# Computing an FFN's gate and up with the weights stationary, and moving the weight remainders to VectorE

**Profiler page.** The page is one execution under the profiler, slowest core; times in us unless marked ns, Lnnn a source line. Parts: engine busy times, 40 slices in busy tenths (PEclk is TensorE's granted clock), DMA queues, the critical chain, the costliest instruction groups (busy, mean ns, idle before and its releaser), DMA issues.

```text
span 333.7 us, 3956 instructions; the slowest of 8 cores (330.8 to 333.7 us)
## 1 busy us (share of the span) xinstructions
PE 308.8 (93%) x1505; PEld 248.4 (74%) x1505; DVE 198.0 (59%) x256; ACT 162.3 (49%) x245; POOL 45.7 (14%) x73
## 2 busy tenths in 40 slices
PE   5799998699469999599999999999999999999996
PEld 5578886598427688488888888888888888888884
DVE  0585867999978845656553635454444545454423
ACT  1497686754259854247535353443435253434410
POOL 1001414267502236400000000000000000000000
PEclk9999999799959999699999999999999999999999
DMA  5999993332230333313946365554546364550003
GB/s 82 347 326 325 354 325 140 130 102 69 87 122 2 126 130 126 126 20 119 340 154 233 144 202 177 177 200 152 227 134 234 140 217 158 191 188 0 2 1 126
DMA packets 8947, 53.83 MB, mean 161 GB/s; under 512 B 1120, under 2 KB 1248, under 8 KB 3040
## 3 DMA queue, kind: packets, MB, share of 16 engines
q1 hardware_dynamic: 8928, 53.58, 46.6%
HBM read 52.52 MB, written 1.05 MB: 161 GB/s over the span
## 4 chain that ended last, share of the span: by engine, by line
PE 77%; DVE 10%; POOL 4%; ACT 3%; DMA 3%; SPq 1%; issue 1%; ACTq 0%; DVEq 0%
PE bank L158 24%; PE bank L160 23%; PE bank L159 23%; POOL weights_low L1397 3%; DVE neg_max L1169 3%; DMA x_then_y<-in_x 3%; DVE conv_sum L1209 2%; PE bank L389 2%; DVE probs L1163 2%; PE bank L652 1%; DVE row_max L1168 1%; ACT probs L891 1%; SPq L352 1%; ACT probs L894 1%; PE bank L573 1%
## 5 line engine op out<-in xcount | busy, mean ns | idle before, releaser
L1073 DVE TENSOR_TENSOR weights_low<-weights_raw,weights_high 128x2048 fp32r<-128x2048 f32 x38 | 87.2, 2296 | 63.9 <-ACT weights_high L778 63.9
L778 ACT ACTIVATE weights_high<-weights_raw 128x2048 fp32r<-128x2048 f32 x44 | 84.0, 1912 | 34.3 <-PE bank L160 33.8
L158 PE MATMUL bank<-weights_high,y_high 128*128 128x512 f32 x176 | 71.6, 407 | 3.6 <-POOL weights_low L1397 3.6
L159 PE MATMUL bank<-weights_low,y_high 128*128 128x512 f32 x176 | 70.4, 400 | 0.0
L160 PE MATMUL bank<-weights_high,y_low 128*128 128x512 f32 x176 | 70.4, 400 | 0.0
L158 PEld LDWEIGHTS bank<-weights_high,y_high 128*128 128x128 f32 x176 | 33.5, 191 | 11.7 <-POOL weights_low L1397 4.0
L160 PEld LDWEIGHTS bank<-weights_high,y_low 128*128 128x128 f32 x176 | 33.6, 191 | 8.3
L159 PEld LDWEIGHTS bank<-weights_low,y_high 128*128 128x128 f32 x176 | 33.6, 191 | 7.6
L158 PE MATMUL bank<-weights_high,hid_high 128*128 128x512 f32 x88 | 35.7, 405 | 0.0
L160 PE MATMUL bank<-weights_high,hid_low 128*128 128x512 f32 x88 | 34.7, 395 | 0.0
L159 PE MATMUL bank<-weights_low,hid_high 128*128 128x512 f32 x88 | 34.7, 394 | 0.0
(11 more groups left out here) (200 smaller groups left out, 463.8 us busy)
## 6 DMA issues: line engine op xcount, KB each, us to landing
weights_raw<-in_pieces SPq DMA_DIRECT2D x45, 1024.0 KB, 5.0
mask<-in_masks SPq DMA_DIRECT2D x1, 1536.0 KB, 18.1
weights_raw<-in_pieces SPq DMA_DIRECT2D x4, 256.0 KB, 8.4
mem_rows<-in_mem SPq DMA_DIRECT2D x2, 512.0 KB, 15.0
out<-x_then_y SPq DMA_DIRECT2D x4, 256.0 KB, 2.0
x_then_y<-in_x SPq DMA_DIRECT2D x2, 256.0 KB, 6.5
x_then_y<-in_x SPq DMA_DIRECT2D x1, 512.0 KB, 8.5
halo_rows<-in_x SPq DMA_DIRECT2D x1, 512.0 KB, 10.2
```

Of the source, the lines that this page charges most:

```text
L158: pe.matmul(out, sh, mh, start=start, stop=False)
L159: pe.matmul(out, sh, ml, start=False, stop=False)
L778: act.activation(weights(m.wh, i), m.raw[:, i % RAW_SLOTS, :], ACT.Copy).then_inc(s.high_ready, 1)
L1073: dve.tensor_tensor(weights(m.wl, i), m.raw[:, i % RAW_SLOTS, :], weights(m.wh, i), ALU.subtract).then_inc(s.low_ready, 1)
```

**Old kernel.**

| | us |
|---|---|
| median of 3 runs (lowest, highest) | 336.86 (336.66, 337.32) |
| span of the profiled execution, slowest core (5) | 333.7 |
| spans of the eight cores | 330.8 to 333.7 |
| TensorE busy | 308.8 |
| VectorE / ScalarE / GpSimd busy | 198.0 / 162.3 / 45.7 |

**Computes.**

```python
xn = rms_norm(x, norm_mix); mem_n = rms_norm(mem, norm_mem)
q_a, k_a, v_a, c_h, c_b, c_c, q_m = split(xn @ w_in)         # 8 window heads, 2 kv heads, conv, 4 memory heads
a = window attention of 128 keys back, QK-norm, ALiBi, one sink per head
c = c_b * (conv of width 3 over c_c * c_h)
m = attention of 4 heads over 256 memory tokens
y = x + concat(rms_norm(a), rms_norm(c), rms_norm(m)) @ w_out
out = y + (silu(rms_norm(y) @ w_gate) * (rms_norm(y) @ w_up)) @ w_down   # hidden width 2816
```

**Modification.**

- `gate_up` now keeps the weights stationary (128 x 128) and moves both tiles of `y` (256 columns). Gate and up have banks of their own (`G{p}`, `U{p}`), each with two halves of 128 channels; a pair is 96 matmuls of 256 columns.
- The result has channels on the partitions: `turn_hidden` goes. rstd is now per column, so a row `yB` is made: VectorE writes two diagonals, TensorE multiplies them by ones (`y_rstd_row`), ScalarE copies the row to SBUF. VectorE scales gate (`scale_gate`), ScalarE does silu in place, VectorE scales up and multiplies (`hidden`); `high_hidden` and `low_hidden` are one instruction each of 512 columns.
- `y` is turned by halves, across both tiles (`turn_y(t, b)`): a-halves earlier, `out_mem(1, 0)` ahead of `out_attn(1, 1)`. The gain is applied by the split itself, straight from the bank, in four instructions of 128 columns on each of ScalarE and VectorE.
- The six GpSimd remainders move into VectorE's queue; `low_ready` alone is counted.
- The order of the weight pieces and the loads on SP is the same.

```diff
-POOL_SPLIT = (7, 8, 9, 10, 13, 14)
...
-            if i in POOL_SPLIT:
-                engine.wait_ge(s.pool_low_ready, POOL_SPLIT.index(i) + 1)
-            else:
-                engine.wait_ge(s.low_ready, lows_after(i))
+            engine.wait_ge(s.low_ready, highs_after(i))
...
+                def turn_y(t, b):
+                    U[f"mem{t}{b}"].wait_read(pe)
+                    use = U[f"y{t}{'ab'[b]}"]
+                    use.wait_free(pe)
+                    turn(use, 4 * b, m.y[:, t, :])
+                def gate_up(p, half, which, k):
                     i = gu_piece(p, half)
-                    wait_split(pe, i)
-                    use = U[f"gu{p}{t}"]
-                    if p == 0:
-                        pe.wait_ge(s.turned_low, turned(f"y{t}{'ab'[half]}"))
-                    if half == 0:
+                    use = U[f"{which}{p}"]
+                    if which == "G" and k == 0:
+                        wait_split(pe, i)
+                    if half == 0 and k == 0:
                         use.wait_free(pe)
                     for c in range(4):
-                        at = slice(c * BANK, (c + 1) * BANK)
-                        done = three_passes(pe, use[:, :], m.yh[:, 4 * half + c, own(t)], m.yl[:, 4 * half + c, own(t)],
-                                            weights(m.wh, i)[:, at], weights(m.wl, i)[:, at],
-                                            half == 0 and c == 0, half == 1 and c == 3)
-                    if half == 1:
+                        if p == 0 and which == "G" and k == 0:
+                            pe.wait_ge(s.yl_ready, 4 * SPLIT_Y.index("y1" + "ab"[half]) + c + 1)
+                        at = c * BANK + 2 * P * "GU".index(which) + k * P
+                        done = three_passes(pe, use[:, k * TOK:(k + 1) * TOK], weights(m.wh, i)[:, at:at + P], weights(m.wl, i)[:, at:at + P],
+                                            m.yh[:, 4 * half + c, :], m.yl[:, 4 * half + c, :],
+                                            half == 0 and k == 0 and c == 0, half == 1 and k == 1 and c == 3)
+                    if half == 1 and k == 1:
                         done.then_inc(use.filled, 1)
-                    elif t == T - 1:
+                    elif half == 0 and which == "U" and k == 1:
                         done.then_inc(s.piece_used, 1)
-                def turn_hidden(p, t):
-                    U[f"gu{p}{t}"].wait_read(pe)
-                    use = U[f"hT{p}{t}"]
+                def y_rstd_row():
+                    pe.wait_ge(s.ydiag_ready, 1)
+                    use = U["ry"]
                     use.wait_free(pe)
-                    for c in range(2):
-                        last = pe.transpose(use[:, c * P:(c + 1) * P], m.hid[:, t, c * P:(c + 1) * P], m.ident[:, :])
+                    for t in range(T):
+                        last = pe.matmul(use[:, own(t)], m.ones[:, :], m.ydiag[:, t, :], start=True, stop=True)
                     last.then_inc(use.filled, 1)
...
-                    U[f"hT{p}{t}"].wait_read(pe)
+                    pe.wait_ge(s.hl_ready, p + 1)
                     for n in range(2):
                         use = U[f"d{t}{n}"]
                         if p == 0:
-                            use.wait_free(pe)
+                            pe.wait_ge(s.yl_ready, 4 * len(SPLIT_Y))
                         for c in range(2):
...
-                out_mem(0)
+                out_mem(0, 0)
+                out_mem(0, 1)
                 mean_squares("mem1", (6, 7), MEAN_C, (1,))
+                out_mem(1, 0)
                 out_attn(1, 1)
-                turn_y(0)
-                out_mem(1)
-                gate_up(0, 0, 0)
-                turn_y(1)
-                gate_up(0, 0, 1)
-                gate_up(0, 1, 0)
-                gate_up(0, 1, 1)
+                turn_y(0, 0)
+                turn_y(1, 0)
+                out_mem(1, 1)
+                turn_y(0, 1)
+                gate_up(0, 0, "G", 0)
+                gate_up(0, 0, "G", 1)
+                turn_y(1, 1)
+                gate_up(0, 0, "U", 0)
+                gate_up(0, 0, "U", 1)
+                gate_up(0, 1, "G", 0)
+                gate_up(0, 1, "G", 1)
+                y_rstd_row()
+                gate_up(0, 1, "U", 0)
+                gate_up(0, 1, "U", 1)
                 for p in range(1, PAIRS):
                     for half in range(2):
-                        for t in range(T):
-                            gate_up(p, t, half)
-                        if p == 1 and half == 0:
-                            for t in range(T):
-                                turn_hidden(0, t)
+                        for which in "GU":
+                            for k in range(2):
+                                gate_up(p, half, which, k)
                     for t in range(T):
                         down(p - 1, t)
-                        turn_hidden(p, t)
...
+                def high_y(name):
+                    use, b, t = U[name], "ab".index(name[-1]), int(name[1])
                     use.wait_full(act)
+                    for k in range(4):
+                        last = act.activation(m.yh[:, 4 * b + k, own(t)], use[:, k * P:(k + 1) * P], ACT.Copy,
+                                              scale=gain(G_FFN, 4 * b + k))
+                    last.then_inc(s.yh_ready, 1)
+                def take_y_row():
+                    use = U["ry"]
                     use.wait_full(act)
+                    act.activation(m.yB, use[:, 0:TOK], ACT.Copy).then_inc(use.emptied, 1)
+                def silu(p):
+                    U[f"G{p}"].wait_read(act)
+                    act.activation(m.sg[:, :, :], m.sg[:, :, :], ACT.Silu).then_inc(s.silu_ready, 1)
+                def high_hidden(p):
+                    act.wait_ge(s.hid_ready, p + 1)
+                    if p >= 2:
                         wait_used(act, down_piece(p - 2))
+                    act.activation(m.hh[:, p % 2, :, :], m.hid[:, :, :], ACT.Copy).then_inc(s.hh_ready, 1)
...
-                high_turned(m.yh, "y0a", own(0))
-                high_turned(m.yh, "y0b", own(0))
-                high(15)
-                high_turned(m.yh, "y1a", own(1))
-                high_turned(m.yh, "y1b", own(1))
+                high_y("y0a")
+                high_y("y1a")
+                high_y("y0b")
+                high_y("y1b")
                 def square_y(t):
                     for n in range(2):
                         U[f"mem{t}{n}"].wait_read(act)
                 steps.then_wait(square_y(0))
                 square_y(1).then_inc(s.squared, 1)
                 roots("y")
-                silu(0, 0)
+                high(15)
+                take_y_row()
+                silu(0)
                 high(16)
-                silu(0, 1)
-                high(17)
-                for t in range(T):
-                    high_hidden(0, t)
-                high(18)
+                high_hidden(0)
                 for p in range(1, PAIRS):
 
-                    for i in ([] if p == 1 else [3 * p + 14, 3 * p + 15]):
+                    for i in range(3 * p + 14, 3 * p + 16):
                         if i < PIECES:
                             high(i)
-                    for t in range(T):
-                        silu(p, t)
+                    silu(p)
                     if 3 * p + 16 < PIECES:
                         high(3 * p + 16)
-                    for t in range(T):
-                        high_hidden(p, t)
+                    high_hidden(p)
...
+                def low_y(name):
+                    use, b, t = U[name], "ab".index(name[-1]), int(name[1])
+                    dve.wait_ge(s.yh_ready, SPLIT_Y.index(name) + 1)
+                    for k in range(4):
+                        dve.scalar_tensor_tensor(out=m.yl[:, 4 * b + k, own(t)], in0=use[:, k * P:(k + 1) * P],
+                                                 scalar=gain(G_FFN, 4 * b + k), in1=m.yh[:, 4 * b + k, own(t)],
+                                                 op0=ALU.mult, op1=ALU.subtract).then_inc(s.yl_ready, 1)
+                def y_diagonals():
+                    dve.wait_ge(s.newton_done, root("y"))
+                    for t in range(T):
+                        last = dve.tensor_scalar(m.ydiag[:, t, :], m.ident[:, :], m.r["y"][:, t:t + 1], None, ALU.mult)
+                    last.then_inc(s.ydiag_ready, 1)
+                def by_token(a):
+                    return a.rearrange("p (c q) -> p c q", c=2)
+                def row():
+                    return m.yB.unsqueeze(1).to_broadcast([P, 2, TOK])
+                def scale_gate(p):
+                    use = U[f"G{p}"]
+                    if p == 0:
+                        U["ry"].wait_read(dve)
+                    use.wait_full(dve)
                     if p:
+                        dve.wait_ge(s.hid_ready, p)
+                    dve.tensor_tensor(m.sg[:, :, :], by_token(use[:, :]), row(), ALU.mult).then_inc(use.emptied, 1)
```

(86 more changed lines are left out.)

43 lines of the change are left out of this document (10 added, 33 removed).

**After the run.** Change in run time: -2.4%.

The changed kernel takes 329.51 us at the median of its five runs, against 336.66 us for the kernel before measured beside it. Two of the five runs, at 343.5 us, had one die at a granted clock of 0.89 to 0.90 and are left out of the ratio; the median of the other three is 328.59 us. The ratio is 0.9762, with an interval of 0.9733 to 0.979: 8.0 us less. The prediction was 329.0 us, with a range of 324.5 to 334.0.

What follows compares the result with a forecast made beforehand. The prediction took TensorE's own work (93% of the span) plus its waits as the bound. Terms -8.0 + 2.3 + 1.2 - 3.2 = -7.7 us took 336.86 to 329.2, rounded to 329.0; range 324.5 to 334.0.

Steps and rivals of the forecast that it cites:

- Part 1: Attention stage: remainders 7 to 10 move to VectorE, removing its standstills beside GpSimd; -8.0 us, bounds -4 to -9.
- The clock at `out_conv`: Low clock after a 4.3 us wait falls on `out_conv`'s dense TensorE work; +2.3 us, bounds 0 to +3.4.
- Part 2: Way into the FFN: earlier entry and no slow matmuls, against a new wait at the row and low clock; +1.2 us.
- The way in: Entry into the FFN: first gate/up matmul at 135.85 against 137.51, after short waits of 0.6 and 1.1 us; -1.65 us.
- The slow dozen: Twelve low-clock matmuls after the FFN's start at 137.51 go, as the short waits should not lower the clock; -2.3 us.
- The wait at the row: TensorE waits at `y_rstd_row` for high 15, remainder 15, then two diagonals; +3.2 us, bounds 1.5 to 4.5; low clock after, +2.0.
- Part 3: FFN gate/up: halved matmuls cost 0.15 us more per pair, dropped transposes save 0.44; pairs 16.95 us, -3.2 us in all.
- A: Rival: no new clock losses at `out_conv` and the row, or they are hidden; 324.9 us, chance 0.12.
- B: Rival: VectorE stays the bound and refills the freed time, attention stage gives -4 or less; 334.5 us, chance 0.14.
- C: Rival: halved gate/up matmuls can't hide their weight loads over long stretches; slower, 344.8 us at 133 ns, chance 0.05.
- D: Rival: VectorE's stalls aren't GpSimd's doing, so removing its work frees nothing; 344.9 us, chance 0.02.
- E: Rival: the parts cancel and nothing measurable changes; 337 us, chance 0.05.

Runs made afterwards that it cites:

- e1: Kernel before with only the six GpSimd remainders moved into VectorE's queue, FFN as before: 324.42 us, ratio 0.9651 to the kernel before.
- e5: Kernel before with `neg_max` as two 128x1 operations of one tensor and a per-partition scalar, remainders still on GpSimd: 331.94 us, ratio 0.9807.
- e3: Changed kernel with VectorE's two diagonals ahead of remainder 15: 323.35 us, ratio 0.9621 to the kernel before.
- e4: Kernel before with each 512-column gate/up matmul cut into two of 256, y still stationary: 337.45 us, ratio 1.0022.
- e7: e3 with two swaps: mem1's mean before remainder 13 on VectorE, high 14 after y0a and y1a on ScalarE: 324.65 us, ratio 0.9587.
- e8: e3 with both the two swaps of e7 and the throwaway matmuls of e6: 324.44 us, ratio 0.9575 to the kernel before.
- e6: e3 with throwaway matmuls (ones by ones) in two TensorE waits of the attention stage: 325.54 us, ratio 0.9609 to the kernel before.

**Why the prediction was right, and where it wasn't.**

The total held: 7.7 us less was forecast and 8.0 measured. Part of that is luck. On the slowest core the forecast adds up to a span of 326.0, and it was 327.6. No term has the 3.6 us by which that core's first maxima came later; 0.5 us less than forecast was gained up to `out_conv`; and the next two distances came out 0.8 and 1.8 us shorter than forecast (38.33 and 195.85), mostly because the clock cost less. The 3.2 us around the span, which I took as unchanged, were never there. In every run whose cores are listed, of both kernels, the time is 1.75 to 1.95 us above the slowest core's span; by that the profiled execution of before took some 335.5 us (an estimate), less than any run of its median.

**Part 1, -8.0 to `out_conv`.** Measured -7.48 between the slowest cores (-6.7 to -7.5 over all), and e1 shows it by itself. The mechanism (standstill of VectorE beside GpSimd's remainders) was right, its rule too narrow (e5). The waits were placed right and sized wrong: 3.71 instead of 3.3 before the memory scores, 1.54 to 2.77 instead of 4.3 before `out_conv`. `neg_max` is never above 0.3 us; `out_conv` starts at 92.04 on core 0 and at 95.97 on core 4, whose first maxima were 3.6 us late.

**The clock at `out_conv`, +2.3.** Over-sized. It cost nothing on four cores, 1.1 to 1.2 us on three and 2.4 on one. The step that failed is "this lasts as before from the end of a long wait". On cores 0 to 3 one low stretch took in all of the memory scores (2.08 us) and window values (1.9 to 2.0 us for each four), where slack hid it; the wait behind them was 1.54 to 1.57 us, and `out_conv` ran at the upper level. On cores 4 to 7 some of that work ran at the upper level, the wait was 2.58 to 2.77 us, and a second low stretch lay on `out_conv`. Why the cores part so isn't shown. Core 0 of the kernel after, to be set against core 4's rows above (scores 1.13 us, 0.63 at 97.53):

```profile
84.82 2.08 PE L533 MATMUL bank<-mem_kT,mem_qT 64*128 64x256 f32 x8 [3.71 <-DVE probs L1169]
...
88.58 1.92 PE L558 MATMUL bank<-probs_turned,proj 128*64 128x512 f32 x4
...
92.04 0.47 PE L154 MATMUL bank<-weights_high,mix_high 128*128 128x512 f32 x1 [1.54 <-DVE mix_low L1242]
...
92.81 0.40 PE L154 MATMUL bank<-weights_high,mix_high 128*128 128x512 f32 x1
```

**Part 2, +1.2.** The way in, -1.65: measured -1.3 where the clock stayed up (36.4 against 37.68), with waits of 0.46 and 0.89 for the 0.6 and 1.1 worked out. The slow dozen behind the entry is gone, as said: its first 24 matmuls and four transposes take 3.28 us (133.53 to 136.81), the upper level's pitch. The wait at the row, +3.2: 2.98, in the order named, and removed by one swap (e3). The clock behind it, +2.0: nothing on five cores, 1.3 to 1.6 us on cores 1, 5 and 7. Core 5 of the kernel after shows it:

```profile
141.85 0.28 PE L154 MATMUL bank<-y_high,weights_high 128*128 128x256 f32 x1
...
143.40 0.41 PE L154 MATMUL bank<-y_high,weights_high 128*128 128x256 f32 x1
...
146.20 0.28 PE L154 MATMUL bank<-y_high,weights_high 128*128 128x256 f32 x1
```

**Part 3, -3.2.** Pairs of 16.95 us were forecast and take 16.96. The size was right and the reason wrong: I called the extra 0.15 us a pair the cost of halving. e4 puts halving at 0.02 us; the difference belongs to the form with stationary weights. The sum hit since the row I took (the conv stage) has that form. *On the page's rule:* by the Trainium skill, "TensorE: Matmul & The Clock Gate", section "Back-to-back issue gap", a matmul taken alone costs N/2.4 + 2.5 ns. The prediction used that for a stream, and estimated that two matmuls of 256 columns cost 2.5 ns more than one of 512 and leave their loads (P/1.2 ns by the same page, section "LDWEIGHTS (loading the stationary operand)") 2 ns to spare. e4's 2 x 116.8 against 233.2 ns shows 0.4 ns, and both pitches are longer than the 109.2 and 215.8 ns that the formula gives.

**The rivals.** A (no clock losses) was true at `out_conv` and behind the row on some cores each; the slowest core lost 1.2 us at `out_conv` and nothing behind the row. B fell: no refill beyond the sum. C fell by e4, D by e1, E by the result.

**What the sum hid.** I booked remainder 14's departure from GpSimd and the FFN's new form under one heading. e1 separates them: without the new form the FFN starts 33.93 us after `out_conv`, with it 36.4; the end then comes 194.3 and 194.1 us later. The form saves some 3 us behind the entry and spends as much on its wait at the row, and it comes in 2.5 us later. Its worth shows only in e7: 34.97 + 191.2 against e1's 33.93 + 194.3, 2.1 us, where the clock stays up at `out_conv`.

**What to carry to other kernels.**

Before bulk work goes to GpSimd to relieve VectorE, look at which of VectorE's operations run beside it: six remainders moved off VectorE, 13.7 us of its work, left it busier (198.0 us against 191.6 in e1) and cost the kernel 12 us. In an in-order queue, put the short operations for which TensorE will wait ahead of a bulk one that is needed later; one such swap was worth at least 3 us on every core (e3). When a change has two halves, run each alone even if the whole is faster: here one half alone beat the whole.

**What the runs showed of the hardware that was not expected.**

On the chip on which e5 to e8 ran, another than that of e1 to e4, a third granted clock appeared, 0.81 of full speed, for stretches of 5 to 15 us: from about 26 us on cores 2 to 7, and at about 150 us on cores 4 to 7. Here are stretches of e8, core 5; the columns are the stretch and its length, busy time of PE, PEld, DVE, ACT and POOL, the granted clock, the DMA share and GB/s.

```profile
150.00:156.00 6.00, 6.00 (x46) 5.91 (x46) 4.84 (x4) 4.65 (x5) 0.00 (x0) 0.86 0.48 168
156.00:162.00 6.00, 6.00 (x26) 5.04 (x25) 5.04 (x5) 2.25 (x3) 0.00 (x0) 0.81 0.91 322
162.00:170.00 8.00, 8.00 (x67) 8.00 (x66) 2.29 (x1) 3.74 (x2) 0.00 (x0) 0.93 0.78 254
```

TensorE is busy throughout, so no wait of TensorE's brings this level on. In e6 to e8 the last distance was 192.3 to 192.8 us on those cores, against 191.1 to 191.4 on the others: some 1 to 1.6 us, which the other chip did not lose in e3. The Trainium skill's page "TensorE: Matmul & The Clock Gate", section "Seeing it yourself", names a 13/16 level that a peak-current limiter sets for a whole die; the level agrees with these rows, and at 150 us the die (cores 4 to 7) does too. At 26 us cores 2 and 3 had the level and cores 0 and 1 of the same die kept 1.0, and no core kept it for as long as its load lasted.

In the other direction VectorE holds up GpSimd too. Here are VectorE and GpSimd of the kernel after, core 4:

```profile
69.17 2.29 DVE L1079 TENSOR_TENSOR weights_low<-weights_raw,weights_high 128x2048 fp32r<-128x2048 f32 x1
```

```profile
70.96 0.55 POOL L161 TENSOR_TENSOR log_km<-rstd_km 128x8 f32<-128x8 f32 x1 [12.55 <-ACT rstd_km L826]
71.59 0.20 POOL L162 TENSOR_TENSOR log_km<-log_km,mean_sq_km 128x8 f32<-128x8 f32 x1
```

Of two operations of one shape the first, begun beside VectorE's remainder, takes 0.55 us and ends 0.05 us after it (71.46); the second takes 0.20 us. In this profile GpSimd has no share in the chain of work that ended last.
